# Gates moved into the block of rule and attention, query scales made tile by tile, keys and values in four loads

### What does this kernel compute?

```python
def gdn_branch(qkv, z, a, b, conv_buf, s0, conv_w, a_log, dt_bias, out_gain):
    ...
    g = -jnp.exp(a_log.astype(jnp.float32)) * jax.nn.softplus(a.astype(jnp.float32) + dt_bias.astype(jnp.float32))
    beta = jax.nn.sigmoid(b.astype(jnp.float32))
    o, s = gated_delta_chunked(q, k, v, g, beta, s0.astype(jnp.float32))
    ...

def layer(l, x, gdn_buf, gdn_s, ffn_buf, dsa_fn):
    ...
    o_gdn, gdn_buf, gdn_s = gdn_branch(qkv, z, a, b, gdn_buf, gdn_s, ...)
    q = rms_norm(dq.reshape(bsz, t, DSA_HEADS, HEAD_DIM), q_norm[l])
    k = rms_norm(dk.reshape(bsz, t, DSA_KV_HEADS, HEAD_DIM), k_norm[l])
    v = dv.reshape(bsz, t, DSA_KV_HEADS, HEAD_DIM)
    ...
    o_dsa = dsa_fn(l, q, k, v, iq, ik, iw)
    mixed = jnp.concatenate([o_gdn, o_dsa.astype(o_gdn.dtype)], axis=-1)
    x = x + jnp.einsum('bte,ed->btd', mixed, w_out[l])
    ...  # then the feed-forward part
```

### What does the change do?

The gate block goes; its work becomes the head of each engine's stream in the block of rule and attention, with the masks on VectorE split in two, and its sums in two of the rule's PSUM buffers. The eight pieces go; each query tile is squared, summed, and given its root and its scale from the tile that is loaded for the logits anyway, tile 0 ahead of step 0 and tile t + 1 in the second to fourth steps of tile t. The sums go through the PSUM buffer of the transposes. Keys and values are loaded in four parts of 512 tokens by SyncE's queue, the first ahead of step 0, the others at steps 2, 12 and 24.

```diff
-def gates(nc, K, a_log, dt_bias):
...
-    PIECES = 8
-    W_P, W_S, W_T, W_E = 1.5, 1.2, 1.2, 1.6
+    W_S, W_T, W_E = 1.2, 1.2, 1.6
...
+        self.sq = c.sb("a_sq", [P, QH, P])
...
+    def asks(self, s):
+
+        return s < self.NS - QH and s % QH == 1
+
+    def extra(self, s):
+
+        return self.gone(s) + self.asks(s)
...
-        for i in range(self.PIECES):
-            b = i % 2
-            if i >= 2:
-                sp.wait_ge(S["sq"], i - 1)
-            sp.dma_start(self.lg[b][:, 0:1024].rearrange("p (h n) -> p h n", h=QH), K.d_q[:, :, i * 256:(i + 1) * 256].rearrange("m p n -> p m n"))\
-              .then_inc(self.s_piece[b], 16)
-            yield self.W_P
         for t in range(2):
             sp.dma_start(self.qin[t][:, :, :], K.d_q[:, :, t * P:(t + 1) * P].rearrange("m p n -> p m n")).then_inc(self.s_q[t], 16)
+        self.load_keys(sp, 0)
...
+            if s in (2, 12, 24):
+                self.load_keys(sp, 1 + (2, 12, 24).index(s))
...
+    def load_keys(self, sp, g):
+
+        sp.dma_start(self.kt[:, :, g * 512:(g + 1) * 512], self.K.d_kt[:, :, g * 512:(g + 1) * 512]).then_inc(self.s_kv[g], 16)
+        sp.dma_start(self.v[:, 4 * g:4 * g + 4, :], self.K.d_v[:, 4 * g:4 * g + 4, :]).then_inc(self.s_kv[g], 16)
...
     def tensor(self, pe):
         K, S = self.K, self.S
-        for i in range(self.PIECES):
-            pe.wait_ge(S["sq"], i + 1)
-            for t in range(2):
-                for h in range(QH):
-                    n = (i * 2 + t) * QH + h
-                    at = 1024 + h * 256 + t * P
-                    last = pe.matmul(self.p_o[:, n:n + 1], self.lg[i % 2][:, at:at + P], K.ones[:, 0:1], start=True, stop=True)
-            last.then_inc(S["ss"], 1)
-            yield self.W_P
+        self.sums_of(pe, 0, 0)
...
-                        pe.wait_ge(S["kv"], 32)
+                    if h == 0 and t % 4 == 0 and g == t // 4:
+                        pe.wait_ge(self.s_kv[g], 32)
...
+            if self.asks(s):
+                self.sums_of(pe, s // QH + 1, self.turns(s + 1) - 1)
...
+    def sums_of(self, pe, t, i):
+
+        pe.wait_ge(self.S["sq"], t + 1)
+        if i:
+            pe.wait_ge(self.S["copied"], i)
+        for h in range(QH):
+            last = pe.matmul(self.p_t[:, 0, h:h + 1], self.sq[:, h, :], self.K.ones[:, 0:1], start=True, stop=True)
+        last.then_inc(self.S["turn"], 1)
...
     def scalar(self, act):
         K, S = self.K, self.S
         act.dma_start(self.gain[:, :], K.q_gain).then_inc(S["gain"], 16)
-        act.dma_start(self.kt[:, :, :], K.d_kt).then_inc(S["kv"], 16)
-        act.dma_start(self.v[:, :, :], K.d_v).then_inc(S["kv"], 16)
-        for i in range(self.PIECES):
-            act.wait_ge(self.s_piece[i % 2], i // 2 * 16 + 16)
-            if i >= 2:
-                act.wait_ge(S["ss"], i - 1)
-            act.activation(self.lg[i % 2][:, 1024:], self.lg[i % 2][:, 0:1024], ACT.Square).then_inc(S["sq"], 1)
-            yield self.W_P
-        act.wait_ge(S["mean"], 1)
-        act.activation(self.rq[:, :], self.rq[:, :], ACT.Sqrt).then_inc(S["root"], 1)
+        self.square(act, 0)
+        self.take_sums(act, 0, 0)
+        self.root(act, 0)
         for s in range(self.NS + self.LAG + 1):
             n = s - self.LAG
             mine, old = self.groups(s), self.groups(n)
+            if self.asks(s):
+                self.square(act, s // QH + 1)
...
-                    if s == 0:
-                        act.wait_ge(S["scale"], 1)
-                    elif g == 0 and s >= self.DEEP:
-                        act.wait_ge(S["turn"], self.turns(s) - self.gone(s - 1))
+                    if g == 0 and h == 0:
+                        act.wait_ge(S["scale"], t + 1)
+                    if g == 0 and s >= self.DEEP:
...
+            if self.asks(s):
+                self.take_sums(act, s // QH + 1, self.turns(s + 1) - 1)
+            if s and self.asks(s - 1):
+                self.root(act, s // QH + 1)
...
+    def square(self, act, t):
+
+        act.wait_ge(self.s_q[t % 2], t // 2 * 16 + 16)
+        if t:
+            act.wait_ge(self.S["copied"], self.turns((t - 1) * QH + 1) - self.extra((t - 1) * QH))
+        act.activation(self.sq[:, :, :], self.qin[t % 2][:, :, :], ACT.Square).then_inc(self.S["sq"], 1)
+
+    def take_sums(self, act, t, i):
+
+        act.wait_ge(self.S["turn"], i + 1)
+        act.activation(self.rq[:, t * QH:(t + 1) * QH], self.p_t[:, 0, 0:QH], ACT.Copy, scale=1.0 / HD).then_inc(self.S["copied"], 1)
+
+    def root(self, act, t):
+
+        part = self.rq[:, t * QH:(t + 1) * QH]
+        act.wait_ge(self.S["mean"], t + 1)
+        act.activation(part, part, ACT.Sqrt).then_inc(self.S["root"], 1)
+
+    def mean(self, dve, t, i):
+
+        part = self.rq[:, t * QH:(t + 1) * QH]
+        dve.wait_ge(self.S["copied"], i + 1)
+        dve.tensor_scalar(part, part, EPS, None, ALU.add).then_inc(self.S["mean"], 1)
+
+    def scale(self, dve, step, t):
+
+        part = self.rq[:, t * QH:(t + 1) * QH]
+        dve.wait_ge(self.S["root"], t + 1)
+        step(dve.reciprocal(part, part))
+        dve.tensor_scalar(part, part, SCALE, None, ALU.mult).then_inc(self.S["scale"], 1)
+
     def vector(self, dve):
         K, S = self.K, self.S
         step = Chain(dve, S["step"])
         dve.tensor_scalar(self.tri[:, :], K.below[:, 384:512], 0.0, None, ALU.is_lt).then_inc(S["consts"], 1)
         dve.tensor_scalar(self.shut[:, :], K.ident[:, :], NEG, None, ALU.mult).then_inc(S["consts"], 1)
-        for i in range(self.PIECES):
-            yield self.W_P
-        dve.wait_ge(S["ss"], self.PIECES)
-        dve.tensor_scalar(self.rq[:, :], self.p_o[:, 0:self.NS], 1.0 / HD, EPS, ALU.mult, ALU.add).then_inc(S["mean"], 1)
-        dve.wait_ge(S["root"], 1)
-        step(dve.reciprocal(self.rq[:, :], self.rq[:, :]))
-        dve.tensor_scalar(self.rq[:, :], self.rq[:, :], SCALE, None, ALU.mult).then_inc(S["scale"], 1)
+        self.mean(dve, 0, 0)
+        self.scale(dve, step, 0)
         for s in range(self.NS + self.LAG + 1):
             n = s - self.LAG - 1
+            if s and self.asks(s - 1):
+                self.mean(dve, s // QH + 1, self.turns(s) - 1)
+            if s > 1 and self.asks(s - 2):
+                self.scale(dve, step, s // QH + 1)
...
+                if n == 0:
+                    pool.wait_ge(ready, 1)
...
+class Gates:
+
+
+    def __init__(self, c, K, a_log, dt_bias, p_cum, p_all):
...
+        self.p_cum, self.p_all = p_cum, p_all
+        self.S = {n: c.sem(f"g_{n}") for n in "load step abs exp one ln g cum cum_exp iota sig alog diff freed ready".split()}
+
+    flat = staticmethod(lambda t: t[:, :, :].rearrange("p t h -> p (t h)"))
+
+    def sync(self, sp):
+        sp.dma_start(self.bias[:, 0, :], self.dt_bias.broadcast_to([P, GH])).then_inc(self.S["load"], 16)
+        sp.dma_start(self.bias[:, 1, :], self.a_log.broadcast_to([P, GH])).then_inc(self.S["load"], 16)
+
+    def gpsimd(self, pool):
+        pool.iota(self.rowi[:, :], pattern=[[0, P]], base=0, channel_multiplier=1)
+        pool.iota(self.coli[:, :], pattern=[[1, P]], base=0, channel_multiplier=0).then_inc(self.S["iota"], 1)
+
+    def vector(self, dve):
+        K, S, flat, x, pos, e, bias = self.K, self.S, self.flat, self.x, self.pos, self.e, self.bias
+        step = Chain(dve, S["step"])
+        row = lambda i: bias[:, i, :].unsqueeze(1).broadcast_to([P, TILES, GH])
+        dve.wait_ge(S["iota"], 1)
+        step(dve.tensor_tensor(self.both[:, :], self.rowi[:, :], self.coli[:, :], ALU.bitwise_xor))
+        dve.wait_ge(S["load"], 32)
+        step(dve.tensor_tensor(x[:, :, :], K.small[:, :, 0:GH], row(0), ALU.add))
+        step(dve.tensor_scalar(pos[:, :, :], x[:, :, :], 0.0, None, ALU.max))
+        dve.scalar_tensor_tensor(out=x[:, :, :], in0=pos[:, :, :], scalar=-2.0, in1=x[:, :, :], op0=ALU.mult, op1=ALU.add).then_inc(S["abs"], 1)
+        self.masks(dve, step, 0, 4)
+        dve.wait_ge(S["exp"], 1)
+        dve.tensor_scalar(e[:, :, :], e[:, :, :], 1.0, None, ALU.add).then_inc(S["one"], 1)
+        dve.wait_ge(S["ln"], 1)
+        step(dve.tensor_tensor(x[:, :, :], pos[:, :, :], e[:, :, :], ALU.add))
+        dve.wait_ge(S["alog"], 1)
+        dve.scalar_tensor_tensor(out=K.g[:, :, :], in0=x[:, :, :], scalar=-1.0, in1=row(1), op0=ALU.mult, op1=ALU.mult).then_inc(S["g"], 1)
+        dve.wait_ge(S["sig"], 1)
+        step(dve.tensor_scalar(K.beta[:, :, :], K.beta[:, :, :], 1.0, None, ALU.add))
+        step(dve.reciprocal(K.beta[:, :, :], K.beta[:, :, :]))
+        dve.wait_ge(S["cum"], 1)
+        step(dve.tensor_copy(flat(K.decay_sum), self.p_cum))
+        dve.tensor_copy(flat(K.glast), self.p_all).then_inc(S["freed"], 1)
+        dve.wait_ge(S["freed"], 1)
+        dve.tensor_tensor(flat(K.kdec), flat(K.glast), flat(K.decay_sum), ALU.subtract).then_inc(S["diff"], 1)
+        self.masks(dve, step, 4, LEVELS)
+        dve.wait_ge(S["cum_exp"], 3)
```

(85 more changed lines are left out.)

### What did one profiled run look like?

One profiled execution on the slowest core, in us unless ns is written; L12 is line 12 of the kernel. 1 busy time (PEld: TensorE's weight loads), 2 busy tenths in 40 slices (PEclk: granted clock), 3 DMA queues, 4 the chain that ended last, 5 costly groups with the idle time before them and its releaser, 6 DMA issues. The chain is left out here.

```text
span 4814.7 us, 51474 instructions
## 1 busy us (share of the span) xinstructions
PE 4014.5 (83%) x19226; PEld 3209.8 (67%) x19290; DVE 2131.5 (44%) x4175; ACT 1490.0 (31%) x2357; POOL 706.9 (15%) x564
## 2 busy tenths in 40 slices
PE   6768686878757888898877825998999999979999
PEld 4434354544426877777766824448999999968877
DVE  1155898889872443343232272223344344431200
ACT  1102565556542444444431200112222222221211
POOL 0010000000002322222110002111111111114433
PEclk8879898989875898998885555999999999989999
DMA  2033121211013111111013002321111111135433
GB/s 64 26 106 101 43 64 48 63 35 59 24 51 106 45 36 37 38 31 40 12 30 123 35 1 88 105 88 37 53 53 35 53 53 35 53 118 175 131 106 114
DMA packets 285863, 302.47 MB, mean 63 GB/s; under 512 B 33652, under 2 KB 230420, under 8 KB 279383
## 3 DMA queue, kind: packets, MB, share of 16 engines
q1 hardware_dynamic: 270170, 256.80, 18.4%
q10 hardware_dynamic: 13408, 22.44, 1.4%
q0 software_dynamic: 2112, 20.97, 1.2%
HBM read 206.35 MB, written 94.10 MB: 62 GB/s over the span
## 5 line engine op out<-in xcount | busy, mean ns | idle before, releaser
L552 PE MATMUL chan_p_g<-ht,chan_w 128*128 128x412 f32 (+1 forms) x1920 | 730.0, 526 | 35.8 <-ACT chan_flat L593 20.0
L1665 PE MATMUL up_p_g<-ht_high,up_wh 128*128 128x412 f32 (+1 forms) x1760 | 617.9, 351 | 0.1
L1665 PE MATMUL up_p_g<-ht_low,up_wh 128*128 128x412 f32 (+1 forms) x1760 | 615.9, 350 | 0.0
L1665 PE MATMUL up_p_g<-ht_high,up_wl 128*128 128x412 f32 (+1 forms) x1760 | 615.7, 350 | 0.0
L552 PEld LDWEIGHTS chan_p_g<-ht,chan_w 128*128 128x128 f32 x1920 | 375.0, 198 | 296.9 <-issue 241.6
L2065 ACT ACTIVATE chan_signed<-chan_sc,chan_trial 128x512 bf16<-128x512 f32 (+6 forms) x224 | 305.0, 1362 | 146.7 <-DVE chan_trial L2120 132.2
L1683 ACT ACTIVATE up_pre<-up_p_g 128x412 f32<-128x412 f32 (+1 forms) x220 | 113.3, 515 | 748.3 <-PE up_p_g L1665 748.3
L1665 PEld LDWEIGHTS up_p_g<-ht_high,up_wh 128*128 128x128 f32 x1760 | 331.8, 189 | 1.7 <-issue 0.5
L1665 PEld LDWEIGHTS up_p_g<-ht_low,up_wh 128*128 128x128 f32 x1760 | 331.5, 188 | 1.2
L1665 PEld LDWEIGHTS up_p_g<-ht_high,up_wl 128*128 128x128 f32 x1760 | 331.5, 188 | 0.4
L2106 DVE TENSOR_SCALAR_CACHE_REDUCE chan_tie<-chan_sc,chan_trial 128x384 bf16<-128x384 f32 (+6 forms) x224 | 316.1, 1411 | 7.6
(11 more groups left out here) (519 smaller groups left out, 6802.3 us busy)
## 6 DMA issues: line engine op xcount, KB each, us to landing
down_a<-scratch_act SPq DMA_DIRECT2D x88, 512.0 KB, 3.6
scratch_act<-up_acc SPq DMA_DIRECT2D x22, 1028.0 KB, 5.2
up_w<-in_w_up SPq DMA_DIRECT2D x44, 512.0 KB, 6.3
chan_iq<-scratch_iq SPq DMA_DIRECT2D x28, 512.0 KB, 7.2
scratch_qkv<-chan_acc SPq DMA_DIRECT2D x12, 1028.0 KB, 3.9
chan_w<-in_w_in SPq DMA_DIRECT2D x24, 512.0 KB, 4.1
mid_raw<-scratch_qkv SPq DMA_DIRECT2D x16, 768.0 KB, 5.4
proj_x<-in_x_prompt SPq DMA_DIRECT2D x16, 512.0 KB, 3.2
```

The costliest lines, as they stand in the source:

```text
L552: last = pe.matmul(p_g[at % BANKS][:, 0:cols.stop - cols.start], w[n % 2][:, k, :], K.ht[:, k, cols], start=(k == 0), stop=(k == KD - 1))
L1665: last = pe.matmul(p_g[u][:, 0:cols.stop - cols.start], wp[s][:, k, :], hp[:, k, cols], start=(k == 0 and m == 0), stop=(k == KD - 1 and m ...
```

### How long did it take before?

| | before |
| --- | --- |
| time, median of 3 runs (lowest to highest) | 4829.94 us (4825.85 to 4834.21) |
| the profiled execution: its time, span | 4815.95 us, 4814.7 us |
| TensorE, VectorE, ScalarE, GpSimd busy over the span | 83%, 44%, 31%, 15% |
| mean granted clock of TensorE | 0.872 |
| 1447 to 1465 us: TensorE busy, granted clock, DMA | 3.73 of 18.00 us, 0.50, 342 GB/s |
| 1580 to 1600 us: TensorE busy, granted clock, DMA | 19.50 of 20.00 us, 1.00, 35 GB/s |
| 1640 to 1760 us: TensorE, ScalarE busy, granted clock | 106.60, 51.59 of 120.00 us, 0.91 |

### What was expected?

The block of rule and attention was taken as TensorE-bound once running, its head bound by loads, gates and waits. 39 us off the head less 12 us of added idle time gave net 27 us: 4803 us, range 4776 to 4824.

### Faster or slower?

Faster: a run takes 0.68% less time than it did.

The changed kernel takes 4795.49 us (median of 6 runs, 4794.83 to 4796.89), the kernel before 4827.9 us (6 runs, 4825.27 to 4834.21): a ratio of 0.9932, interval [0.9919, 0.9945], 32.4 us less.

A forecast was written before the change was run, and what follows sets the result against it.

The forecast's parts named there:

- The gates overlap the loads: Block's head: raw tiles load under the gates, so the rule's first square starts near 1435 us, 12 us earlier.
- the rule's second square follows at once: Block's head: with a quarter of keys and values ahead and no pieces, most of 18 us goes, some 13 net.
- The sums of squares fall where the clock is mostly full: TensorE: sums of squares remain but fall tile by tile at a mostly full clock; about 14 of 29 us saved.
- All in all 39 us off the head, all on the path: Block's head: sum of the savings from gates, second square and sums of squares, 39 us, all on the path.
- The tiles' roots, sums and hand-overs cost 12 us: 15 tiles: table loads, VectorE's wait for roots and TensorE's buffer hand-over show as 0.8 us idle each, 12 us.
- Net 27 us, 4803 us: Whole kernel: 27 us net gain, giving 4803 us, 8 times in 10 between 4776 and 4824.
- The way to the other side: Root and wait stall both streams 3 us in 15 tiles, 45 us against 39 saved, about 4836; slower: chance 0.06.

### Why was the prediction right, and where its terms were off?

The main cause of the 32.4 us: the head of the block of rule and attention became 49.9 us shorter, from 93.2 to 43.3 us up to the rule's first Gram products, as the gates run while the first loads are on their way and the pass over the eight query pieces is gone. Two things took part of it back: the sums of squares that are now made tile by tile behind the head, 14.8 us of TensorE's time, and the square roots of the query tiles, now one per tile, which cost 19.3 us. Both parts that shorten the head are needed. With the gates alone moved into the block the kernel took 4816.61 us, with only the scales tile by tile and the split loads 4811.95, with all of the change 4795.49, against 4827.09 before.

- **The gates overlap the loads, and the rule's first square comes 12 us earlier, near 1435 us.** Right at the head: 1435.49 us in place of 1446.70. As a term of a sum that is all on the path it doesn't hold: beside the tile-by-tile scales the gates are worth 16.5 us, alone they are worth 10.5, though the head then led by 23.9 us. Most of what was lost of the lead went in the first pair of chunks, where TensorE was granted 0.62 of its clock in place of 0.73 and took 107.8 us for as many matmuls as had taken 92.5.
- **With a quarter of the keys and values ahead, and no pieces, the rule's second square follows at once, some 13 us net.** The distance of the two squares fell from 18.0 to 8.9 us, 9.1 less. What stands there now is ScalarE's wait of 4.91 us for the sums of the first tile, and its root. The quarter does its part at the head: with keys and values loaded whole again the distance was 14.6 us and the first Gram products came 7.7 us later. But that kernel took 4796.87 us, only 1.4 more.
- **The sums of squares fall where the clock is mostly full, 14 of 29 us saved.** TensorE's time for them went from 28.1 to 17.7 us, 10.4 less.
- **All in all 39 us off the head, all on the path.** The size was near, and the path was wrong. The 39 us have the later sums taken off; with the 14.8 us of TensorE's time for these taken off, the 49.9 us become an estimated 35. But a lead at the head isn't all on the path: of the 23.9 us of lead with the gates alone moved, 10.5 were left in the kernel's time, and of the 7.7 us that the split loads give, 1.4.
- **The tiles' roots, sums and hand-overs cost 12 us.** Too small: the roots alone cost 19.3 us (4795.49 against 4776.24 without them). What costs was named rightly, table loads for a root between exponentials. The loads rose from 33 to 59 in the block, 26 times 1.283 us or 33.4 us of ScalarE's time. ScalarE is idle for more than half of that block, but its program is in order, and the root stands ahead of the copy that frees the transposes' buffer: TensorE's wait for that copy is 19.1 us with the roots and 10.8 without. The other 11 us aren't traced to a wait; in the two pairs of chunks that gained most without the roots, 6.6 and 6.5 us, TensorE's granted clock was higher too, 0.86 in place of 0.84 and 0.93 in place of 0.89. Between the exponential and the root the timeline shows only the load: the exponential's last step starts at 1614.95 and lasts 0.19 us, the load starts at 1615.16 and the root at 1616.45 us, so a switch costs about 1.3 us. In the Trainium skill, "ScalarE: Activation LUTs", section "Table sets: the hidden batching unit", advises to batch activations by set, as an exponential and then a root load two tables. The traces agree, with 26 more loads for 15 more roots. The section "What ACT_TABLE_LOAD costs" of that page of the Trainium skill states about 1283 ns for a load, as here, and a drain of about 1380 ns with it. The drain isn't seen here.
- **Net 27 us, 4803 us.** The measured 4795.49 lies within the range, 7.5 us lower, and that is in part luck. By what its terms measured, an estimated 35 us at the head less 19.3 for the roots, some 16 us would be left of the 32.4. The other 16 or so are in no term of the prediction, and no run takes them apart. They lie behind the head: with the roots of 15 tiles left out, the last six pairs of chunks took 779.0 us, 13.5 less than in the kernel before, though 8.6 us of the tiles' sums fall there. A part may be the clock: the kernel before ran 20 us of its second pair at a granted clock of 0.52 in one of two traces, at 0.91 in the other. The way to the other side, 3 us a tile, asked for 45 us; the roots cost 19.3 us over 15 tiles, 1.3 us each.

The time of the block differs between executions of one kernel too: a first trace of the kernel before was 10.2 us shorter in this block than a second one, for which one stretch of 20 us at a granted clock of 0.52 in place of 0.91 is most of the reason. What makes the clock stay low in the first pair when only the gates move stays open; it was seen, not taken apart.

### What carries over to other kernels?

Put the small work that readies a stage beside the stage's first loads, and make from the tile at hand what a pass over all tiles was made for: here the head of the block fell from 93.2 to 43.3 us. But before a batched square root is split over tiles, count the table loads and look at what stands behind it in its engine's program: 15 roots among exponentials cost 19.3 us on an engine that is idle more than half the time. A lead at the head counts only once it is measured at the end of the block: with the gates alone moved, 10.5 of 23.9 us were left, and the first pair of chunks, where most was lost, ran at a lower granted clock.

### What was not expected of the hardware?

TensorE can stay at its low level for long while it is busy: in the kernel with the gates alone moved, from 1500 to 1580 us, granted 0.51 and busy 76.15 of 80 us; in the changed kernel, in a window of 40 us, with no idle time at all by the profile:

```profile
1480.00:1520.00 40.00, 40.00 (x182) 38.48 (x182) 9.25 (x30) 9.83 (x23) 9.64 (x13) 0.50 0.05 14
1520.00:1560.00 40.00, 39.64 (x304) 36.04 (x304) 12.55 (x39) 19.98 (x43) 10.35 (x12) 0.95 0.16 45
```

The columns are the stretch, its length, the busy time of TensorE, its weight loads, VectorE, ScalarE and GpSimd, the granted clock, and DMA share and GB/s. In the next 40 us, at 0.95 and as busy, TensorE got through 304 matmuls in place of 182, of shapes that differ in part. When the clock rises differs between executions of one kernel and between kernels that differ only at the head, and a pair of chunks took 8 us (one kernel, two executions) to 15 us (the gates alone moved) longer where it was lower, of the order of what either half of this change brings alone, 10.5 and 15.1 us.
